# Stacked turns of two experts, whole normalised rows from ScalarE, and diagonal first turns in a two-layer decoder kernel

## What was changed

- Start: x comes in two transfers, a semaphore for each tile; the first chunk of weights goes ahead of the small inputs, and its key half has a semaphore of its own. TensorE does three products of ones (`WARM`) before the rows come.
- `norm_apply` is gone, at the start and in layer 1. DVE scales the identity matrix by `rstd` to a diagonal matrix, and `norm_flip` is a product of the raw rows with it, 16 products in place of 16 turns.
- The columns a, b move into the plan, behind the first projected tile, with the operands exchanged: `w_ab` is the weights, 256 columns of `xT` move. The result has 16 rows; ACT copies it, and two small turns bring it back (`ab_turn`).
- Routing: behind the logits ACT writes both tiles' normalised rows whole (`whole`, in the place of `xT`). The low part is then a subtraction on DVE. That of tile 0 goes behind the picking of experts, that of tile 1 behind the one-hot matrices, in two pieces. The copies to `xs` on DVE go ahead of the weights of the combination; POOL waits for the offsets alone, and ACT's first silu waits for the weights.
- Experts: gate and up of expert 0 change column halves, silu and `hh` of expert x go to rows 64x to 64x + 63, and `turn_pair` turns the stack of both with two turns of 128 rows in place of four of 64.

```diff
@@ -72,7 +73,11 @@
         fill(max(0, j * KT - sent))
 
     pairs = NH // 2
-    fill(12)
+    fill(8)
+    plan.append(("ab", 0, 0))
+    fill(4)
+    plan.append(("ab_turn", 0, 0))
+    fill(8)
...
+        diag = scr[:, 2048:2304].rearrange("p (c n) -> p c n", c=TT)
+        ab_cols = scr[0:2 * NH, 2304:2560]
...
+        whole = xT[:, :, :].rearrange("p k t -> p (k t)").rearrange("p (c k q) -> p c k q", c=TT, k=KT)
...
-        sg = scr[:, 1280:1792].rearrange("p (b f) -> p b f", b=2)
-        hh = scr[:, 1792:2304].rearrange("p (b f) -> p b f", b=2)
+        sg = scr[:, 1280:1536]
+        hh = scr[:, 1536:1792]
...
-            slot_count[at] += 16 * len(chunk_parts(name))
+            slot_count[at] += 16
...
+        def wait_keys(eng, name):
+
+            eng.wait_ge(sem(f"k_landed{CHUNKS[name]}"), 16 * (int(name[2]) // 2 + 1))
...
-                for dst, src in chunk_parts(name):
-                    sp.dma_start(dst, src).then_inc(sem(f"chunk_landed{CHUNKS[name]}"), 16)
+                for n, (dst, src) in enumerate(chunk_parts(name)):
+                    sp.dma_start(dst, src).then_inc(sem(("chunk_landed", "k_landed")[n] + str(CHUNKS[name])), 16)
...
-            sp.dma_start(h[:, :, :], x[0].rearrange("(c p) d -> p c d", p=P)).then_inc(sem("x_landed"), 16)
+            for c in range(TT):
+                sp.dma_start(h[:, c, :], x[0].rearrange("(c p) d -> p c d", p=P)[:, c, :]
+                             ).then_inc(sem(f"x_landed{c}"), 16)
...
             load_gain(0, attn_norm[0])
+            load_chunk("qk0")
             sp.dma_start(conv_rows, gdn_conv[0].rearrange("t (n c) -> (t n) c", c=P)).then_inc(first, 16)
+            for i, row in enumerate((gdn_a_log, gdn_dt_bias)):
+                sp.dma_start(ab_row[:, i, :], row.broadcast_to([P, NH])).then_inc(first, 16)
             sp.dma_start(w_ab[:, :, :], gdn_w_in[0].rearrange("(p k) n -> p k n", k=KT)[:, :, 4 * D:4 * D + 16]
                          ).then_inc(first, 16)
-            for i, row in enumerate((gdn_a_log, gdn_dt_bias)):
-                sp.dma_start(ab_row[:, i, :], row.broadcast_to([P, NH])).then_inc(first, 16)
-            for name in ORDER[:WSLOTS]:
+            for name in ORDER[1:WSLOTS]:
                 load_chunk(name)
...
-                pool.memset(xs[:, :, SLOTS:], 0.0).then_inc(sem("pad_set"), 1)
-                pool.wait_ge(sem("pad_set"), layer + 1)
+                link(pool.memset(xs[:, :, SLOTS:], 0.0))
                 pool.wait_ge(sem("xs_act"), 4 * layer + 4)
                 pool.wait_ge(sem("xs_dve"), 4 * layer + 4)
-                pool.wait_ge(sem("routed"), layer + 1)
+                pool.wait_ge(sem("route_dve"), 3 * layer + 3)
...
-            norm_apply(0)
-            act.wait_ge(sem("first_landed"), 5 * 16)
+            act.wait_ge(sem("gain_landed"), 16)
             norm_gain(0, 0, xT)
...
-            act.wait_ge(sem("decay_dve"), 1)
-            link(act.activation(d[1], d[1], ACT.Exp, scale=-1.0))
-            link(act.activation(d[1], d[1], ACT.Ln, bias=1.0))
-            link(act.activation(d[4][:, 0:NH], ab_row[:, 0, :], ACT.Exp))
-            act.activation(d[2], d[2], ACT.Exp, scale=-1.0).then_inc(sem("decay_act"), 1)
...
+                elif name == "ab":
+                    act.wait_ge(sem("start_done"), 2)
+                    act.activation(ab_cols, bank[5][0:2 * NH, 0:T], ACT.Copy).then_inc(sem("decay_act"), 1)
+                elif name == "ab_turn":
+                    act.wait_ge(sem("decay_dve"), 1)
+                    link(act.activation(d[1], d[1], ACT.Exp, scale=-1.0))
+                    link(act.activation(d[1], d[1], ACT.Ln, bias=1.0))
+                    link(act.activation(d[4][:, 0:NH], ab_row[:, 0, :], ACT.Exp))
+                    act.activation(d[2], d[2], ACT.Exp, scale=-1.0).then_inc(sem("decay_act"), 1)
...
+                act.wait_ge(sem("logits_done"), layer + 1)
+                for c in range(TT):
+                    act.activation(whole[:, c], h[:, c, :].rearrange("p (q k) -> p k q", k=KT), ACT.Copy,
+                                   scale=rstd[:, c:c + 1]).then_inc(sem("whole_ready"), 1)
+                act.wait_ge(sem("route_dve"), 3 * layer + 1)
...
-                    act.activation(sg[64:128, x, :], bank[4 + x][0:64, 0:FE], ACT.Silu).then_inc(sem("sg_ready"), 1)
+                    g = 64 * (1 - x)
+                    act.activation(sg[64 * x:64 * x + 64, :], bank[4 + x][g:g + 64, 0:FE], ACT.Silu
+                                   ).then_inc(sem("sg_ready"), 1)
...
                 q0 = NE // 2 * layer
+                act.wait_ge(sem("routed"), layer + 1)
...
-                m = (0, 3).index(n) + 1
-                turn_tiles(n, lambda c, k: xh[:, c, k, :], ((sem("xh_dve"), m), (sem("xh_act"), m)))
+                for c in range(TT):
+                    pe.wait_ge(sem("diag_ready"), TT * (0, 3).index(n) + c + 1)
+                    for k in range(KT):
+                        col = T * (k % 2) + P * c
+                        ins = pe.matmul(bank[k // 2][:, col:col + P], h[:, c, k:D:KT], diag[:, c, :],
+                                        start=True, stop=True)
+                        if c == 1 and k % 2:
+                            ins.then_inc(sem("norm_flip"), 1)
...
+            pe.wait_ge(sem("mask_set"), 6)
+            for _ in range(WARM):
+                pe.matmul(bank[7][:, :], ones[:, :], ones[:, :].unsqueeze(1).broadcast_to([P, 4, P]),
+                          start=True, stop=True)
             pe.wait_ge(sem("mask_set"), 10)
             norm_flip(0)
-            pe.wait_ge(sem("first_landed"), 5 * 16)
-            pe.transpose(bank[4][:, 0:96], conv_rows, ident[0:96, 0:96]).then_inc(sem("start_done"), 1)
-            for c in range(TT):
-                for k in range(KT):
-                    if c == 0:
-                        wait_turned(0, k)
-                    ins = pe.matmul(bank[5][:, 16 * c:16 * c + 16], xT[:, k, P * c:P * c + P], w_ab[:, k, :],
-                                    start=(k == 0), stop=(k == KT - 1))
-            ins.then_inc(sem("start_done"), 1)
...
-                    source, col, _ = tile_of(j)
+                    source, col, ct = tile_of(j)
+                    if j == 0:
+                        wait_turned(0, k)
                     if k == 0:
                         wait_chunk(pe, source)
+                        if 8 <= ct < 16:
+                            wait_keys(pe, source)
...
+                elif name == "ab":
+
+                    pe.wait_ge(sem("first_landed"), 4 * 16)
+                    pe.transpose(bank[4][:, 0:96], conv_rows, ident[0:96, 0:96]).then_inc(sem("start_done"), 1)
+                    for k in range(KT):
+                        ins = pe.matmul(bank[5][0:2 * NH, 0:T], w_ab[:, k, :], xT[:, k, :],
+                                        start=(k == 0), stop=(k == KT - 1))
+                    ins.then_inc(sem("start_done"), 1)
+                elif name == "ab_turn":
+
+                    pe.wait_ge(sem("decay_act"), 1)
+                    for c in range(TT):
+                        ins = pe.transpose(bank[6][:, 64 + 16 * c:80 + 16 * c], ab_cols[:, P * c:P * c + P],
+                                           ident[0:2 * NH, 0:2 * NH])
+                    ins.then_inc(sem("start_done"), 1)
...
-                    pe.wait_ge(sem("xl_gather"), TT * layer + c + 1)
+                    pe.wait_ge(sem("xl_gather"), 3 * layer + c + 1)
                     pe.wait_ge(sem("one_hot_ready"), TT * layer + c + 1)
                     for k in range(4):
                         ins = gather(k, c)
                         if c == 1:
                             ins.then_inc(sem("gather_done"), 1)
+                pe.wait_ge(sem("xl_gather"), 3 * layer + 3)
...
                         for a in range(2):
-                            ins = pe.matmul(bank[4 + x][64 * a:64 * a + 64, 0:FE], rows, w[:, a, k, :],
+                            o = 64 * (a if x else 1 - a)
+                            ins = pe.matmul(bank[4 + x][o:o + 64, 0:FE], rows, w[:, a, k, :],
                                             start=(k == 0), stop=(k == KT - 1), skip_group_check=True)
...
-                    for x in range(2):
-                        for j in range(2):
-                            ins = pe.transpose(bank[6][:, P * x + 64 * j:P * x + 64 * j + 64],
-                                               hh[64:128, x, j:FE:2], ident[64:128, 64:128])
+                    for j in range(2):
+                        ins = pe.transpose(bank[6][:, P * j:P * j + P], hh[:, j:FE:2], ident[:, :])
...
-                            ins = pe.matmul(bank[7][64 * x:64 * x + 64, :], hr[:, b, P * x + 64 * j:P * x + 64 * j + 64],
+                            ins = pe.matmul(bank[7][64 * x:64 * x + 64, :], hr[:, b, P * j + 64 * x:P * j + 64 * x + 64],
...
-            def norm_apply(n):
-                dve.wait_ge(sem("norm_rstd"), 2 * n + 1)
```

(52 more changed lines are left out.)

47 lines of the change are left out of this document (20 added, 27 removed).

## The computation

```python
def rms_norm(x, gain):
    return x * lax.rsqrt(jnp.mean(x * x, axis=-1, keepdims=True) + NORM_EPS) * gain

proj = rms_norm(h, attn_norm[0]) @ w_in        # q, k, v, z, and 16 columns a, b
g = -jnp.exp(a_log) * jax.nn.softplus(a + dt_bias);  beta = jax.nn.sigmoid(b)
...
hg = jnp.einsum("td,edf->tef", xf, w_gate[gi])
hu = jnp.einsum("td,edf->tef", xf, w_up[gi])
hh = jax.nn.silu(hg) * hu * cw[:, :, None]
y = y + jnp.einsum("tef,efd->td", hh, w_down[gi])
```

## Where the time went without the edit

| | us |
|---|---|
| three runs | 983.72, 983.74, 984.79 (median 983.74) |
| the profiled execution, its own time | 984.86 |
| its span, first to last instruction | 983.2 |
| TensorE busy | 920.0 (94%) |
| VectorE busy | 360.5 (37%) |
| ScalarE busy | 262.7 (27%) |
| GpSimd busy | 80.7 (8%) |
| mean granted clock of TensorE | 0.978 |

### Its profile

How to read it: one execution, slowest core, us unless ns; L and a number is a source line. 1 busy time by engine, 2 the same in 40 slices (tenths; PEclk the granted TensorE clock), 3 DMA queues, 4 the chain that set the end, 5 groups by cost and what they waited for, 6 DMA issues and landing times.

```text
span 983.2 us, 13944 instructions
## 1 busy us (share of the span) xinstructions
PE 920.0 (94%) x5169; PEld 581.6 (59%) x5169; DVE 360.5 (37%) x857; ACT 262.7 (27%) x531; POOL 80.7 (8%) x157
## 2 busy tenths in 40 slices
PE   5989898997999999999998979999999999999986
PEld 5877777655556555555554458874665555555542
DVE  2474746536156222222223220351732222222233
ACT  2243232422132222121212233560322211222221
POOL 5000000000011101010100000120010010101000
PEclk9999998999999999999999989999999999999999
DMA  9815110322076999999999673200489999999701
GB/s 307 310 41 172 41 46 1 138 88 86 1 297 248 422 421 420 421 421 422 422 414 365 264 257 128 98 1 0 172 341 420 421 421 421 423 422 422 301 23 43
DMA packets 60132, 247.68 MB, mean 252 GB/s; under 512 B 10704, under 2 KB 19632, under 8 KB 35376
## 3 DMA queue, kind: packets, MB, share of 16 engines
q1 hardware_dynamic: 60080, 246.98, 63.1%
HBM read 245.92 MB, written 1.05 MB: 251 GB/s over the span
## 4 chain that ended last, share of the span: by engine, by line
PE 80%; DVE 11%; ACT 5%; issue 2%; POOL 1%; DMA 1%; DVEq 0%; POOLq 0%; ACTq 0%
PE bank L1273 23%; PE bank L1300 11%; PE bank L910 9%; PE bank L1311 7%; PE bank L940 5%; PE bank L1176 3%; PE bank L1092 2%; PE bank L953 2%; PE bank L1017 2%; PE bank L1285 2%; PE bank L1030 1%; PE bank L1282 1%; PE bank L883 1%; DVE moe_w L1482 1%; PE bank L1127 1%
## 5 line engine op out<-in xcount | busy, mean ns | idle before, releaser
L1273 PE MATMUL bank<-moe_w,scr 128*64 128x256 f32 x1344 | 152.8, 380 | 0.1
L1273 PEld LDWEIGHTS bank<-moe_w,scr 128*64 128x64 f32 x1344 | 96.4, 137 | 59.9 <-issue 18.5
L940 PE MATMUL bank<-xT,wring 128*128 128x256 f32 x384 | 97.7, 399 | 0.0
L1800 DVE SCALAR_TENSOR_TENSOR xh_part<-bank,row_w,xh_part 128x512 fp32r<-128x512 f32 x64 | 48.0, 751 | 111.4 <-PE bank L1311 68.7
L1300 PE MATMUL bank<-moe_w,scr 128*64 128x512 f32 x352 | 84.3, 599 | 4.5 <-DVE xh_part L1800 3.2
L910 PE MATMUL bank<-wring,xT 128*128 128x512 f32 x192 | 84.7, 602 | 0.0
L811 ACT ACTIVATE scr<-bank 64x256 f32<-64x256 f32 x64 | 24.1, 376 | 211.0 <-PE bank L1273 211.0
L1311 PE MATMUL bank<-xh_part 128*128 128x512 f32 x256 | 77.3, 424 | 2.3 <-DVE xh_part L1800 2.3
L940 PEld LDWEIGHTS bank<-xT,wring 128*128 128x128 f32 x384 | 72.8, 201 | 9.2 <-issue 0.2
L828 ACT ACTIVATE xh_part<-bank,row_w 128x512 fp32r<-128x512 f32 x64 | 44.1, 689 | 121.5 <-PE bank L1300 63.5
L1273 PE MATMUL bank<-wring,scr 128*64 128x256 f32 x640 | 73.0, 381 | 0.0
(11 more groups left out here) (279 smaller groups left out, 1137.6 us busy)
## 6 DMA issues: line engine op xcount, KB each, us to landing
moe_w<-in_moe_w_gate_dram SPq DMA_DIRECT2D x44, 1024.0 KB, 13.3
moe_w<-in_moe_w_up_dram SPq DMA_DIRECT2D x44, 1024.0 KB, 15.3
moe_w<-in_moe_w_down_dram SPq DMA_DIRECT2D x44, 1024.0 KB, 16.2
wring<-in_moe_w_gate_dram SPq DMA_DIRECT2D x20, 1024.0 KB, 14.7
wring<-in_moe_w_up_dram SPq DMA_DIRECT2D x20, 1024.0 KB, 16.8
xT<-in_moe_w_down_dram SPq DMA_DIRECT2D x10, 1024.0 KB, 16.7
wring<-in_moe_w_down_dram SPq DMA_DIRECT2D x10, 1024.0 KB, 18.7
wring<-in_gdn_w_in_dram SPq DMA_DIRECT2D x8, 1024.0 KB, 13.0
```

Source lines behind the costliest of these rows:

```text
L940: ins = pe.matmul(bank[j % 2][:, 0:T], chunk(source)[:, k, col:col + P], xT[:, k, :], start=(k == 0), stop=(k == KT - 1))
L1273: ins = pe.matmul(bank[4 + x][64 * a:64 * a + 64, 0:FE], rows, w[:, a, k, :], start=(k == 0), stop=(k == KT - 1), skip_group_check=True)
L1800: dve.scalar_tensor_tensor(out=y_low, in0=bank[7][:, :], scalar=row_w[:, x:x + 1], in1=y_high[:, a, :].bitcast(F32), op0=ALU.mult, op1=ALU ...
```

## Timing with the edit

Run time went down by 2.8%.

The changed kernel takes 957.74 us (median of four, 951.11 to 960.86) against 984.26 of the kernel before beside it: ratio 0.9719, 95% interval 0.9666 to 0.9771 (the ratios here are taken over all executions, not as quotients of the medians). Its profiled execution took 958.11, with a span of 956.4; before it was 983.2. The forecast was 958. The sum came out, its terms did not: the turns brought far more than their term, the start and layer 1's norm far less.

The account below looks back on a forecast made before the run. TensorE was taken as the bound, 80% of the chain and always busy in the experts. Gains 11.2 + 8.0 + 5.4 + 1.0 = 25.6 us took 984.86 to 959.3, 958.1 on the median's scale: forecast 958, range 951.5 to 967 (0.8).

Parts of the forecast that it names:

- The turn of a pair: Experts: two turns of 128 rows replace four of 64, saving 0.35 us a pair, 11.2 in all (8.0 to 12.8).
- The 32 full pairs: Experts: the saving of 0.35 us was counted for each of 32 pairs, giving 11.2 us.
- The cover: Experts: 0.56 us between the end of ScalarE's copy of the turned rows and the product needing it; it stays.
- The start: Start of the kernel: first projection at 11.0 us, 20 products and a, b done earlier; 8.0 us gained, upper end 9.45.
- eight products of 128 columns cost 0.24 each: Start and layer 1's first norm: price of the diagonal products, 1.95 us for eight at full clock.
- The wait for the small inputs: Start: TensorE at `ab` waits for inputs now behind 2 MB of weights; one of several waits given 0.65 us together.
- The rival of dear products: Both norms: a diagonal product costs four turns instead of two, 2 us lost at each norm, 962 us; chance 0.04.
- Routing: Both layers' routing: gathers start earlier, 3.2 us gained in layer 0 and 2.2 in layer 1, together 5.4 (3.5 to 6.4).
- The first silu: After routing: ScalarE's first silu waits for the weights of the combination, costing nothing, at most 0.5 us.
- Layer 1's norm: Layer 1's first norm: scaled identity and eight products replace a pass and eight turns; 1.0 us gained (-0.1 to 1.85).
- Warming products: Start: three products of ones cost nothing and raise TensorE's clock; without faster TensorE, 2.8 us lost in the first products.
- the rival of a slow start: Start: TensorE stays slow despite the products of ones, so the start brings 3.1 us, 963 us in all; chance 0.12.

Follow-up runs that it names:

- the second execution: The changed kernel run again unchanged on the same chip: 957.54 us (953.15 to 959.22), ratio 0.9719.
- the strides of two and four: The changed kernel with diagonal products reading every second column for tile 0, every fourth for tile 1, instead of every eighth; sixteen products at the start took 5.85 us.

## Review

### Why the prediction came out

That the total came out within 0.3 us is luck: a term that was too small and others that were too large cancelled, and the kernel's own executions spread over 10 us.

**The turn of a pair: right in kind, 11.2 forecast, 17.5 measured.** The step that failed is the price of the four turns that go. I read 0.62 for them, up to the start of the scatter, and bounded what replaces them at 0.22 to 0.37; the new turns take 0.15 there. I had also charged the first two turns to themselves: 0.37 before, 0.28 once turns of 128 rows follow. And from the scatter to the product behind it 0.04 goes (1.14 to 1.10). Of the 0.60, going over to 64 rows and back was 0.35, and no part of my range could hold it. The 32 full pairs were a second slip, the other way: in a layer's first pair no scatter stands behind the turns, TensorE waits for ScalarE's copy (0.68 in layer 1, before as after), and only 0.37 goes (1.73 to 1.36). In its last pair TensorE waits for VectorE behind the turns, and nothing goes: 2.26 from the first turn to the product behind the scatter, before and after (526.22 to 528.48, 509.76 to 512.02). Fourteen times 0.60 and 0.37 make the 8.7 us of a layer. The Trainium skill, "TensorEngine Tiling (Array Packing)", Key Properties, says that a change of the tiling mode drains TensorE. The runs fit that: the loads start late at each change, and the price here is 0.35 us for going there and back. That a drain is the reason is not shown. The cover held: the copy ends at 408.12 and the product starts at 408.48, 0.36 left of 0.56. No pair waited for a weight, as forecast.

**The start: 8.0 forecast, 5.25 in the profile (3.45 in the second execution), about 4 at the products.** Square, factor and diagonals came as forecast (factor of tile 1 at 8.13 against 8.0). What failed is "eight products of 128 columns cost 0.24 each", taken from rows that read neighbouring columns; `h` is read with a stride of eight. It cost 4.2 us at the first projection, and all that followed was as forecast: 20 products and a, b 12.9 us after it, 12.75 forecast. The wait for the small inputs never showed.

**The rival of dear products** had this price: a diagonal product costs four turns (0.49 against 0.126). It rested on a rule of the Trainium skill and was given 0.04, since my rows spoke against it. The ratio of four was met, but not as that rule of the Trainium skill has it: with neighbours the product is 0.24, as my rows said. The 16-byte lines of the Trainium skill's "SBUF — State Buffer", Door 1: The DMA port swizzle, would have told, as the strides of two and four showed.

**Routing: 5.4 forecast, 3.4 in the profile, 6.0 in the second execution.** In layer 0 the low parts cost what was forecast (1.22 for a subtraction, against 1.3), and the wait for a copy is gone. The gather comes 2.2 us nearer to the end of the logits (290.62 to 302.94, then 285.64 to 295.79), not 2.8: 0.57 is lost again to the embedding ahead of the sums, which I had foreseen only for layer 1. Taking that wait away gave nothing, so this 0.57 is not a loss to be had back. In layer 1 the clock decides: 0.9 us gained in one execution, 3.5 in another, so whether this term was off can't be told from two executions. The first silu was to wait 0.5 at most. In layer 0 it starts 5.06 us after the first gate product (303.25 to 308.31) and before 3.72 (310.95 to 314.67), since its table load, over by then before, now starts at 307.02, when the gate product is done. That is more than forecast and still cost nothing. In layer 1, where silu is late in the same way (its load at 701.81), the first pair's turns start 10.51 us after the first gate product, before and after (698.05 to 708.56, 715.96 to 726.47).

**Layer 1's norm: +1.0 forecast, -1.9 measured.** The same step failed: 16 strided products at 0.49 in place of turns, and not even slower at half clock. My range had -0.1 as its lower end. The 1.4 us that the key products gave back were in no term either.

**Warming products:** they cost nothing, as forecast, but in the changed kernel they brought nothing either; there the rival of a slow start had no ground, with or without them. With turns in place of diagonal products they bring 0.6 us.

### What to carry to other kernels

Price an instruction by a row that has its access pattern as well as its shape: a float32 weight whose neighbours lie 16 or 32 bytes apart (a stride of four or eight) doubled the product here at full clock, a stride of two cost almost nothing, and a turn hardly noticed. Count the places where pieces of 64 rows stand between pieces of 128: here going over and back once was worth three turns. When a sum comes out, look at its terms by stretches of the trace: here a kernel better by 0.6% of the time lay in the term that had failed.

### What was unexpected of the hardware

A weight load with a stride of eight didn't depend on the clock: ten loads in 2 us at a granted clock of 0.50, nine at 1.00. At 0.50 neighbours were hardly faster, 0.21 a load against 0.24; at 1.00 they took 0.11. A turn of rows with the same stride shows almost none of it, 0.126 us against 0.49 for the product. And turns of 64 rows cost 0.115 us each, as much as turns of 128 (0.12); only the change of the size costs, 0.35 there and back.
